# Eight table copies issued by GpSimd behind the first and the sixth barrier

### What is the reference?

```python
def first_block(x, ctx, ...):                      # x: 512 x 1024, ctx: 256 x 1024
    px = modulate(rms_norm(x, norm1)) @ w_in       # q, k, v, five more projections
    pc = modulate(rms_norm(ctx, norm1)) @ w_in
    na_x = neighbourhood_attention(q, k, v, k_ctx, v_ctx, na_rpb)
    hg_x, _ = hgrn2_mixer(...)                     # gated linear attention, both directions
    x = x + gt1 * (concat(na_x, hg_x) @ w_out)
    x = x + gt2 * peer_ffn(modulate(rms_norm(x, norm2)), peer_wq, peer_keys, peer_u, peer_v)
    return rms_norm(x, norm_f)

def peer_ffn(h, wq, sub_keys, u, v):
    s = scores of (h @ wq) against 2 x 128 sub-keys per head
    idx, g = best 16 of the 16 x 16 best pairs per head, softmax of their scores
    a = gelu(sum_d(u[idx] * h))
    return sum_k(g * a * v[idx])

def second_block(x, ...):                          # two layers: attention, conv_ffn
    ...
```

### What does the change do?

GpSimd takes four more copies from SyncE's list, 32 in place of 28. Four are issued behind the first barrier, right after the load of the attention bias table, and four behind the sixth barrier, ahead of the load of the retrieval keys. SyncE no longer issues four copies behind the load of the fourth wq chunk (named "fourth query chunk" in the change), and the loop in which GpSimd issued its last four copies, behind the split of the third wq chunk, finds nothing left. The 20 copies in neighbourhood attention and the four ahead of barrier 6 stay.

```diff
-POOL_COPIES = NA_HEADS // 2 * NCB + 12
+POOL_COPIES = NA_HEADS // 2 * NCB + 16
...
         _more = 2 if _c % 4 == 0 and _c < FIRST["out"] else int(_c < FIRST["wq"])
-        _more = 4 if _c == FIRST["wq"] + 3 else _more
     COPIES_AFTER[_c] = range(_n, _n + _more)
...
             barrier(pool, 1)
             pool.dma_start(BT, t["na_bias"]).then_inc(s_bt, 16)
+            for _ in range(4):
+                copy_rows(pool, next(late), uv_copied_late)
             barrier(pool, 2)
...
             barrier(pool, 6)
 
+            for _ in range(4):
+                copy_rows(pool, next(late), uv_copied_late)
             pool.dma_start(KEYS, t["keys"]).then_inc(s_keys, 16)
```

### What does the profiler show before the change?

One profiled execution on the slowest core, in us unless ns is written; L12 is line 12 of the kernel. 1 busy time (PEld: TensorE's weight loads), 2 busy tenths in 40 slices (PEclk: granted clock), 3 DMA queues, 4 the chain that ended last, 5 costly groups with the idle time before them and its releaser, 6 DMA issues. The chain is left out here.

```text
span 3439.0 us, 38992 instructions
## 1 busy us (share of the span) xinstructions
PE 2775.5 (81%) x14561; PEld 2306.7 (67%) x14561; DVE 2075.3 (60%) x3720; ACT 1222.6 (36%) x2191; POOL 803.0 (23%) x724
## 2 busy tenths in 40 slices
PE   6999888995565565565666679989999999899998
PEld 5887677785455555455555667667888777778886
DVE  3224686587776854784455545357875465678753
ACT  2112433245555555555556531242220102422201
POOL 0002453124444444444444412001000000110000
PEclk9999999997777777767777879989999999999999
DMA  6999999789999999999999952202232231022222
GB/s 219 316 296 283 302 302 300 222 302 389 421 421 421 420 422 421 420 416 421 419 420 418 421 227 92 74 1 86 97 98 92 80 116 56 1 92 97 93 91 80
DMA packets 155057, 848.12 MB, mean 247 GB/s; under 512 B 15440, under 2 KB 15696, under 8 KB 88208
## 3 DMA queue, kind: packets, MB, share of 16 engines
q0 software_dynamic: 82624, 575.97, 41.5%
q1 hardware_dynamic: 72272, 269.99, 24.8%
HBM read 841.70 MB, written 136.31 MB: 284 GB/s over the span
## 5 line engine op out<-in xcount | busy, mean ns | idle before, releaser
L210 PE MATMUL PS<-AR_r,RHI 128*128 128x512 f32 (+2 forms) x1912 | 751.4, 393 | 27.4 <-DVE RING_r L1615 8.5
L909 PE MATMUL PS<-IDN,HL 128*128 128x128 f32 x2688 | 488.5, 353 | 331.0 <-ACT HL L1435 331.0
L212 PE MATMUL PS<-AR_r,RING_r 128*128 128x512 f32 (+2 forms) x1912 | 746.9, 391 | 0.0
L1821 DVE SCALAR_TENSOR_TENSOR AR<-AR 128x1024 f32<-128x1024 f32 x410 | 501.3, 1224 | 368.4 <-DMA AR<-peer_uv,XC 368.0
L909 PEld LDWEIGHTS PS<-IDN,HL 128*128 128x128 f32 x2688 | 423.0, 184 | 395.4 <-ACT HL L1435 388.4
L211 PE MATMUL PS<-AR_r,RHI 128*128 128x512 f32 (+1 forms) x1688 | 657.6, 390 | 0.0
L555 POOL DMA_INDIRECT AR<-peer_uv,XC x410 | 467.6, 1141 | 616.1 <-ACT HL L1435 315.1
L1613 DVE CAST RHI<-RING 128x1024 fp32r<-128x1024 f32 x256 | 178.7, 698 | 450.7 <-DMA RING<-in_wstream 448.1
L210 PEld LDWEIGHTS PS<-AR_r,RHI 128*128 128x128 f32 x1912 | 364.5, 191 | 107.7 <-issue 19.1
L212 PEld LDWEIGHTS PS<-AR_r,RING_r 128*128 128x128 f32 x1912 | 364.0, 190 | 74.1
L909 PE MATMUL PS<-IDN,AR 128*128 128x128 f32 x1408 | 255.4, 353 | 174.1 <-ACT AR L1435 174.1
(11 more groups left out here) (369 smaller groups left out, 3740.5 us busy)
## 6 DMA issues: line engine op xcount, KB each, us to landing
RING<-in_wstream SPq DMA_DIRECT2D x304, 512.0 KB, 3.5
peer_uv<-in_peer_u SPq DMA_DIRECT2D x50, 1024.0 KB, 17.1
peer_uv<-in_peer_v SPq DMA_DIRECT2D x50, 1024.0 KB, 17.7
peer_uv<-in_peer_u POOLq DMA_DIRECT2D x14, 1024.0 KB, 22.1
peer_uv<-in_peer_v POOLq DMA_DIRECT2D x14, 1024.0 KB, 23.0
AR<-peer_uv,XC POOLq DMA_INDIRECT x410, 14.5
XL<-in_xl SPq DMA_DIRECT2D x1, 2048.0 KB, 8.1
AR<-in_strips POOLq DMA_DIRECT2D x1, 2048.0 KB, 8.1
```

Source lines behind the costliest of these rows:

```text
L210: pe.matmul(out, sh, mh, start=start, stop=False)
L212: return pe.matmul(out, sl, mh, start=False, stop=stop)
L909: mm = pe.matmul(sum_bank(tt, k), scaled_row(n)[:, P * k:P * k + P], IDN[:], start=(j == 0 and k % 4 == 0), stop=(j == SLOTS - 1), is_tran ...
L1821: dve.scalar_tensor_tensor(u, u, 1.0, HT[:, n // SLOTS, :], ALU.mult, ALU.mult, accum_out=RAW[:, n:n + 1]).then_inc(dotted, 1)
```

### How fast was the old version?

| what | value |
| --- | --- |
| median of 3 runs | 3441.47 us (3430.22 to 3447.2) |
| profiled execution, span | 3439.0 us |
| TensorE busy | 2775.5 us, 81% of the span |
| VectorE busy | 2075.3 us, 60% |
| ScalarE busy | 1222.6 us, 36% |
| GpSimd busy | 803.0 us, 23% |
| moved by DMA | 848.12 MB, mean 247 GB/s |
| GpSimd copies into `peer_uv` | 28 of 1024 KB, 22.1 and 23.0 us to landing in the median |

### What was expected?

The prediction took the DMA engines to set the pace as the projections start. It summed +12 us behind barrier 1, +1 behind barrier 6 and -3 in the wq stage to about +10: 3451 us, range 3438 to 3464 us.

### Faster or slower?

About level: a run takes 0.47% more time than it did.

| kernel | median | range | runs |
| --- | --- | --- | --- |
| before | 3440.83 us | 3430.21 to 3451.30 us | 19 |
| after | 3455.48 us | 3445.24 to 3463.72 us | 19 |

The ratio is 1.0047, with a 95% interval of 1.0038 to 1.0056: the change costs 14.65 us in the medians. The two profiled executions have spans of 3439.0 and 3458.9 us, 19.9 us apart, so late in the traces some 5 us of a shift belong to the executions and not to the change.

The account below looks back on a forecast made before the run.

Parts of the forecast that it names:

- Four more copies in a full stretch: Start of projections behind barrier 1: four 1 MB copies take 14 to 16 us of all DMA engines; counted +12 us.
- The deduction of a few microseconds for the gap ahead of the barrier: Before the full stretch at barrier 1: only a few microseconds of the copies' 14 to 16 us can fall there.
- The chunks on the other queue land later by as much: Projections behind barrier 1: chunk loads on the other queue land later by the copies' DMA time, within the +12 us.
- TensorE has no spare time to make it up: After the late chunks in the projections: TensorE, busy 17.96 and 17.79 us of 20, cannot recover the +12 us.
- Behind barrier 6 the four copies fit into nearly free DMA time: Behind barrier 6, DMA share 0.31: copies may delay the next output chunk by a microsecond or so; counted +1 us.
- The emptier wq stage gives back 3 us: Wq stage, eight copies gone: VectorE's 1.29 us chunk wait returns, plus what earlier chunks may smooth; counted -3 us.

### Why was the prediction right in its mechanism, and which terms were off?

The forecast was 3451 us, 10 us slower, in a range of 3438 to 3464 us; measured are 3455.48 us, 14.65 us slower. A change within 0.5% was given the largest chance, 0.77, and came true narrowly: the ratio is 1.0047, its interval 1.0038 to 1.0056. The main cause is the one it named: **four copies of 1 MB were put into the projections just behind barrier 1, where the DMA engines are already full, and TensorE waits for the chunks that land later by the DMA time of those copies.** With these four moved alone the kernel took 3456.06 us against 3440.73, all of the loss.

- *Four more copies in a full stretch cost about 12 us there, since at 263 to 303 GB/s they take 14 to 16 us.* Right in mechanism, sized too small. From barrier 1 to barrier 2 it takes 255.5 us in place of 240.0, so 15.5 us; with these four copies alone it takes 256.5. The deduction of a few microseconds for the gap ahead of the barrier was the error: the copies were issued from 72.5 to 74.8 us, and the DMA engines had been idle from 58 to 74 us, so hardly anything of the gap was left to use. With the four copies issued at 52 us, ahead of the barrier, the run took 3439.96 us against 3440.99: there the gap takes all of them. With eight copies behind the barrier the loss was 29.05 us, about twice 14.65, so it goes with the bytes.
- *The chunks on the other queue land later by as much.* Shown. The loads of the second and the third k chunk were issued within 0.5 us of before and landed 14.5 and 15.3 us later. TensorE's wait for split chunks rose from 4.3 to 17.5 us. It is not the second queue that costs: with four copies issued by GpSimd and four of SyncE's taken out of the same stretch, the kernel took 3440.02 us against 3440.73. The Trainium skill states in "DMA: Bandwidth & Descriptors", section "Issuing engines are not separate DMA queues", that transfers run on the same 16 DMA engines whichever engine starts them, and interleave. This pair of runs agrees, with a ratio of 1.0002.
- *TensorE has no spare time to make it up.* Shown. The shift is 14.4 us at barrier 2, 13.9 us at barrier 6 and 15.3 us at the first gather.
- *Behind barrier 6 the four copies fit into nearly free DMA time, +1 us.* Not settled, and nothing speaks against it. TensorE's wait for a tile to be emptied, behind a chunk that landed late, rose from 0.4 to 2.9 us. With GpSimd's last four copies moved from the wq stage to behind barrier 6, and nothing else, the kernel took 3447.10 us against 3440.73, ratio 1.0011, an interval of -2 to +10 us. But the whole change, which has this part too, took no longer (3455.48 us) than the four copies behind barrier 1 alone (3456.06 us).
- *The emptier wq stage gives back 3 us.* No run shows this gain. The 1.29 us that VectorE waited for a chunk on the way to the indices did go. But with the eight copies left out altogether the kernel took 3442.45 us against 3440.73, ratio 1.0001, an interval of -5 to +6 us: nothing measurable came back, though 3 us are not excluded. The trace of that run speaks against them, as far as one trace can: counted from the load of the retrieval keys behind barrier 6, the first gather came 2.5 us sooner and the 20th still 2.3 us, but the 21st, which waits for TensorE to free a slot, came 1.4 us later and the 25th 2.6 us later (196.0 us against 193.4). The forecast counted a gain at the first gather as a gain at the end.

So the sum as measured is about +15 for the first part, a few microseconds or none for the second, and nothing measurable in place of -3 for the wq stage. The two terms that were off, +12 and, if the wq stage gives back nothing, -3, both made the forecast too low; no luck of opposite errors made it right, but a mechanism that holds and a range of 26 us.

Of the 15.5 us in the projections the waits account for 13.2. About 1.4 us more can't come from the copies: at 60.0 to 62.6 us, before the first copy behind barrier 1 was issued at 72.52 us, seven matmuls took 0.63 us in place of 0.39 and started 0.43 us apart in place of 0.23 (7 x 0.20 us; TensorE's granted clock in 60 to 80 us was 0.92 in place of 1.00). From there to the end of the projections 20 matmuls took over 0.55 us, and 21 before, so the lower mean clock in 100 to 120 us (0.74 in place of 0.91) cost no more there. The rest of the 15.5 us is open. With the four copies behind barrier 1 alone none of the early matmuls ran slowly and 37 later ones did, so there the clock is part of the 256.5 us.

### What carries over to other kernels?

In these runs a background copy cost its DMA time where the DMA engines were full and the stage behind them had no slack, whoever issued it; look for the stretch whose DMA share is near zero and issue it there, even if it is only 16 us long and 20 us away. Removing traffic where something else set the pace gave nothing measurable back: before a gain is counted, follow it to the next point that waits for all of it (here the 25th gather and not the first). And a queue's load is best read as bytes over a whole stage: 65.6 MB before and 69.6 MB after the change, at the same rate of 296 GB/s, give 14 of the 15 us without any single wait.

### What did the runs show that was not expected?

- With the four copies issued at 52 us, the gap ahead of barrier 1 took 4 MB in full, at 213 to 286 GB/s, though barrier 1 itself came later (the bias table's load behind it was issued at 77.37 us in place of 72.60) and the clock was granted at 0.53 and 0.62 from 58 to 66 us. All that was left of it at barrier 2 was 2.5 us, and in the run's time nothing.
- In the full stretch the issue was held up too. SyncE's instructions for a copy took 0.5 to 0.6 us in the median and up to 11.09 us in the kernel after (6.39 us before), and the load of the fourth k chunk, behind them in program order, was issued at 99.24 us in place of 86.06. The second and third k chunk were late without this:

```profile
79.47 11.09 SPq L408 DMA_DIRECT2D peer_uv<-in_peer_v  x1
90.61 8.59 SPq L408 DMA_DIRECT2D peer_uv<-in_peer_u  x1
99.24 5.02 SPq L446 DMA_DIRECT2D RING<-in_wstream  x1
```

The first column is the start, the second the duration in the timeline of SyncE of the kernel after.
